# Five instead of four projection blocks of the second mixer multiplied by column quarters inside the first layer's expert phase

**Profiler page.** One profiled execution on the slowest core, in us unless ns is written; L12 is line 12 of the kernel. 1 busy time (PEld: TensorE's weight loads), 2 busy tenths in 40 slices (PEclk: granted clock), 3 DMA queues, 4 the chain that ended last, 5 costly groups with the idle time before them and its releaser, 6 DMA issues.

```text
span 1146.5 us, 13954 instructions
## 1 busy us (share of the span) xinstructions
PE 869.9 (76%) x6214; PEld 451.3 (39%) x6214; DVE 219.6 (19%) x490; ACT 125.9 (11%) x325; POOL 23.5 (2%) x38
## 2 busy tenths in 40 slices
PE   9999996966666656478999999888665576575654
PEld 8867553422121212245666646443222222232312
DVE  3844221111011000011216634110001010101002
ACT  1312110000000001001102422000000000000002
POOL 1000000100000000000003000000000000000000
PEclk9999998988797888889999999898889979889888
DMA  9964689999999999999999338999999999999995
GB/s 357 427 270 147 245 345 428 421 429 428 428 428 428 426 428 428 428 427 428 426 426 402 153 118 325 421 427 427 426 429 428 427 428 426 428 429 428 426 426 236
DMA packets 33887, 441.63 MB, mean 385 GB/s; under 512 B 5920, under 2 KB 6048, under 8 KB 7072
## 3 DMA queue, kind: packets, MB, share of 16 engines
q1 hardware_dynamic: 32624, 440.13, 91.4%
q10 hardware_dynamic: 1200, 0.56, 0.2%
HBM read 439.63 MB, written 1.05 MB: 384 GB/s over the span
## 4 chain that ended last, share of the span: by engine, by line
issue 40%; PE 34%; DMA 23%; DVE 2%; ACT 0%; POOL 0%; POOLq 0%
DMA ring<-in_moe_slots 23%; PE bank L1005 5%; PE bank L830 5%; PE bank L929 4%; PE bank L976 3%; PE bank L1057 3%; PE bank L990 2%; PE bank L962 1%; PE bank L1245 1%; PE bank L1185 1%; PE bank L1190 1%; PE bank L782 1%; PE bank L841 1%; PE bank L1051 1%; PE bank L848 1%
## 5 line engine op out<-in xcount | busy, mean ns | idle before, releaser
L1005 PE MATMUL bank<-ring,arena 128*32 128x512 f32 x2016 | 295.9, 724 | 162.6 <-DMA ring<-in_moe_slots 150.7
L1005 PEld LDWEIGHTS bank<-ring,arena 128*32 128x32 f32 x2016 | 63.0, 122 | 355.2 <-DMA ring<-in_moe_slots 204.9
L976 PE MATMUL bank<-ring,arena 128*32 128x256 f32 x1280 | 81.4, 400 | 25.0 <-DMA ring<-in_moe_slots 20.9
L1922 DVE TENSOR_TENSOR arena<-bank,cols 128x512 f32<-128x512 f32 x32 | 22.1, 692 | 332.2 <-PE bank L962 332.2
L962 PEld LDWEIGHTS bank<-arena,xs 128*128 128x128 f32 x512 | 62.2, 199 | 31.6 <-issue 31.2
L990 PE MATMUL bank<-arena 128*128 128x256 f32 x256 | 71.1, 406 | 0.0
L962 PE MATMUL bank<-arena,xs 128*128 128x128 f32 x512 | 67.8, 288 | 1.8 <-DVE arena L1935 1.2
L976 PE MATMUL bank<-ring,hx 128*32 128x256 f32 x640 | 45.9, 437 | 29.5 <-DMA ring<-in_moe_slots 28.2
L1421 ACT ACTIVATE arena<-bank 128x512 f32<-128x512 f32 x16 | 9.6, 597 | 510.9 <-PE bank L1005 510.9
L976 PEld LDWEIGHTS bank<-ring,arena 128*32 128x32 f32 x1280 | 39.7, 114 | 64.1 <-DMA ring<-in_moe_slots 26.8
L830 PE MATMUL bank<-hx,ring 128*128 128x256 f32 x256 | 56.6, 380 | 0.0
(11 more groups left out here) (263 smaller groups left out, 626.5 us busy)
## 6 DMA issues: line engine op xcount, KB each, us to landing
ring<-in_moe_slots SPq DMA_DIRECT2D x186, 2048.0 KB, 40.4
ring<-in_mixer_slots SPq DMA_DIRECT2D x15, 2048.0 KB, 22.0
arena<-in_moe_slots SPq DMA_DIRECT2D x4, 2048.0 KB, 9.9
hx<-in_moe_slots SPq DMA_DIRECT2D x2, 2048.0 KB, 7.7
ring<-in_mixer_slots SPq DMA_DIRECT2D x2, 1024.0 KB, 8.9
xs<-in_x_turned SPq DMA_DIRECT2D x2, 512.0 KB, 4.5
hx<-in_x SPq DMA_DIRECT2D x2, 512.0 KB, 8.4
out<-xs SPq DMA_DIRECT2D x2, 512.0 KB, 3.1
```

The costliest lines, as they stand in the source:

```text
L976: ins = pe.matmul(y[e * CAP:(e + 1) * CAP, 0:QUARTER], turned[:, f, e * CAP:(e + 1) * CAP], w[:, e, f, :], start=(f == 0), stop=(f == FT - ...
L1005: ins = pe.matmul(hy[half][e * CAP:(e + 1) * CAP, :], xg[buf][:, n, e * CAP:(e + 1) * CAP], slot_e(step)[:, e, half * HALF:(half + 1) * HALF],
L1922: dve.tensor_tensor(xg[buf][:, part * GH:(part + 1) * GH, :], gather_ps[part][:, :].rearrange("p (k c) -> p k c", k=GH), cols[:, at:at + G ...
```

**Old kernel.**

| | before |
|---|---|
| median of 3 runs | 1147.15 us |
| span of the profiled execution | 1146.5 us |
| TensorE matmul busy | 869.9 us (76%) |
| VectorE busy | 219.6 us (19%) |
| ScalarE busy | 125.9 us (11%) |
| read from HBM | 439.63 MB, 384 GB/s over the span |

**Computes.**

```python
def rms_norm(x, g):
    y = x * lax.rsqrt(jnp.mean(x * x, axis=-1, keepdims=True) + RMS_EPS)
    return y * g

def diff_attention(xn, w_qkv, w_o, lq1, lk1, lq2, lk2, norm_g, lambda_init):
    q, k, v = jnp.split(xn @ w_qkv, [DIFF_WIDTH, 2 * DIFF_WIDTH], axis=-1)   # 1024 x 3072
    # q, k: 8 heads x 2 x 64; v: 8 heads x 128
    lam = exp(sum(lq1 * lk1)) - exp(sum(lq2 * lk2)) + lambda_init
    scores = einsum(q, k) * scale - slopes * dist
    probs = softmax(where(allowed, scores, -inf))
    diff = probs[:, :, 0] - lam * probs[:, :, 1]
    out = rms_norm(einsum(diff, v), norm_g) * (1.0 - lambda_init)
    return out.reshape(B, S, DIFF_WIDTH) @ w_o

def hierarchical_moe(xn, ...):
    # top-1 group of 4, top-2 experts of its 8; gates: rows x 32
    for e in range(N_EXPERTS):
        h = t @ w_up[e]                                  # 1024 x 1024
        h = silu(h[:, :512]) * h[:, 512:]
        y = y + gates[:, e:e + 1] * (h @ w_down[e])      # 512 x 1024

def reference(x, ...):
    for layer in range(2):
        h = h + mixer[layer](rms_norm(h, norm_mix_g[layer]), ...)
        h = h + hierarchical_moe(rms_norm(h, norm_ffn_g[layer]), ...)
    return rms_norm(h, final_norm_g)
```

**Patch.** Block 4 (the upper half of q) is loaded one down step later, and a fifth block (the upper half of k) is loaded ahead of the second down step of column quarter 2. Its quarters 0 to 2 are multiplied in pieces between the late down steps, its last quarter in the attention, as block 4's is. The upper half of v, not that of k, becomes block 3. In the attention the half blocks of k are gone; the two row tiles of v's upper half are filled in earlier, as A and B; P2 and P3 are the last quarters of k. GpSimd multiplies four partial results, not two, with the roots; VectorE adds four last quarters, not two.

```diff
--- before.py
+++ after.py
@@ -54,10 +54,10 @@
 
 EXTRAS = (MIX_STEPS + 7, MIX_STEPS + 8, MIX_STEPS + 11)
 QUARTER = D // 4
-CHUNKS = [(0, 0), (1, 0), (2, 0), (1, 1), (0, 1), (2, 1)]
+CHUNKS = [(0, 0), (1, 0), (2, 0), (2, 1), (0, 1), (1, 1)]
 NQ = D // QUARTER
 DEFER = (7, 1)
-EARLY = {0: (1, 0), 1: (1, 1), 2: (1, 2), 4: (1, 4)}
+EARLY = {0: (1, 0), 1: (1, 1), 2: (1, 2), 4: (1, 5), 5: (2, 1)}
 
 
 def is_extra(step):
@@ -188,10 +188,9 @@
 
 
 
-ATTEND = ("S0 S1 P0 A0 A1 T0 S2 V0 B0 T1 S3 V1 B1 T2 S4 P1 V2 C0 T3 S5 V3 C1 T4 QA S6 E0 MA E1 V4 TA T5 DA S7 V5 "
-          "O0 T6 O1 V6 T7 V7 O2 O3").split()
-HALVES = {"A": "dk2", "B": "dk3", "C": "dv2", "E": "dv3"}
-PIECES = ["dq2", "dq3"]
+ATTEND = ("S0 S1 P0 P2 A0 T0 S2 V0 A1 T1 S3 V1 B0 T2 S4 V2 B1 P1 T3 S5 P3 V3 T4 QA S6 MA V4 TA T5 DA S7 V5 O0 T6 O1 "
+          "V6 T7 V7 O2 O3").split()
+PIECES = ["dq2", "dq3", "dk2", "dk3", "dv2", "dv3"]
 
 
 def attend_fills():
@@ -206,8 +205,9 @@
             yield f"dt{x[1]}"
         elif x[0] == "P":
             yield PIECES[int(x[1])]
-        elif x[0] in HALVES:
-            yield HALVES[x[0]] if x[1] == "0" else f"end {HALVES[x[0]]}"
+        elif x[0] in "AB":
+            name = PIECES[4 + (x[0] == "B")]
+            yield name if x[1] == "0" else f"end {name}"
 
 
 
@@ -219,7 +219,7 @@
     + list(attend_fills()) + ["dy2", "dy3", "end mix1.2", "norm3.0", "norm3.1", "end mix1.3", "router1", "norm3.2",
                               "norm3.3", "rank1", "total1"]
 )
-HELD = ("mix1.2", "mix1.3", "dk2", "dk3", "dv2", "dv3")
+HELD = ("mix1.2", "mix1.3", "dv2", "dv3")
 
 
 def assign():
@@ -735,10 +735,11 @@
                 pool.tensor_tensor(xT[:, half * GH:(half + 1) * GH, :], raw[:, half * GH:(half + 1) * GH, :],
                                    spread_roots[1].unsqueeze(1).broadcast_to([P, GH, S]), ALU.mult)\
                     .then_inc(xT_scaled, 1)
-            for i in range(2):
-                late_wait_read(pool, ("part", NQ - 2, 4, i))
-            for i in range(2):
-                v = part_of_chunk(4, i).rearrange("p (a s) -> p a s", a=2)
+            for c in (4, 5):
+                for i in range(2):
+                    late_wait_read(pool, ("part", NQ - 2, c, i))
+            for c, i in ((4, 0), (5, 0), (4, 1), (5, 1)):
+                v = part_of_chunk(c, i).rearrange("p (a s) -> p a s", a=2)
                 pool.tensor_tensor(v, v, spread_roots[1].unsqueeze(1).broadcast_to([P, 2, S]), ALU.mult)\
                     .then_inc(partly_rooted, 1)
             for half in range(2):
@@ -1164,31 +1165,23 @@
 
             def last_part(i):
                 name = PIECES[i]
-                w = slot_k(s1 + 4)
+                w = slot_k(s1 + 4 + i // 2)
                 wait_free(pe, name)
                 for a in range(2):
                     for k in (KT - 2, KT - 1):
-                        n = (2 * i + a) * P
+                        n = (2 * (i % 2) + a) * P
                         ins = pe.matmul(bank_of(name)[:, a * S:(a + 1) * S], w[:, k, n:n + P], xT[:, k, :],
                                         start=(k == KT - 2), stop=(k == KT - 1))
                 full(ins, name)
 
-            def half_chunk(name, part):
-                kind, i = name[:2], int(name[2:]) % 2
-                step = s1 + (5 if kind == "dv" else 3)
-                bank, w = bank_of(name), slot_k(step)
+            def half_chunk(i, part):
+                name = PIECES[4 + i]
                 if part == 0:
-                    wait_slot(pe, step)
+                    wait_slot(pe, s1 + 3)
                     wait_free(pe, name)
-                if kind == "dv":
-                    for k in range(part * GH, (part + 1) * GH):
-                        ins = pe.matmul(bank[:, :], xT[:, k, i * P:(i + 1) * P], w[:, k, :],
-                                        start=(k == 0), stop=(k == KT - 1))
-                else:
-                    n = (2 * i + part) * P
-                    for k in range(KT):
-                        ins = pe.matmul(bank[:, part * S:(part + 1) * S], w[:, k, n:n + P], xT[:, k, :],
-                                        start=(k == 0), stop=(k == KT - 1))
+                for k in range(part * GH, (part + 1) * GH):
+                    ins = pe.matmul(bank_of(name)[:, :], xT[:, k, i * P:(i + 1) * P], slot_k(s1 + 3)[:, k, :],
+                                    start=(k == 0), stop=(k == KT - 1))
                 if part == 1:
                     full(ins, name)
 
@@ -1255,8 +1248,8 @@
                     if i == 0:
                         pe.wait_ge(xT_scaled, 2)
                     last_part(i)
-                elif x[0] in HALVES:
-                    half_chunk(HALVES[x[0]], i)
+                elif x[0] in "AB":
+                    half_chunk("AB".index(x[0]), i)
                 elif x[0] == "S":
                     if i in (DH // 2, DH // 2 + 2):
                         copied([f"dq{i // 2}", f"dk{i // 2}"])
@@ -1498,11 +1491,9 @@
             experts(0)
 
             def attend_copy(name):
-                kind, i = name[:2], int(name[2:])
-                if kind == "dv":
+                i = int(name[2:])
+                if name[:2] == "dv":
                     copy_fill(dv[:, i % TT, (i // TT) * HALF:(i // TT + 1) * HALF], name)
-                elif kind == "dk":
-                    copy_fill(pair(dk, i), name)
                 else:
                     wait_full(act, name)
                 if i % 2:
@@ -1534,8 +1525,8 @@
                     head_squares(0)
                 elif x[0] == "P":
                     attend_copy(PIECES[int(x[1])])
-                elif x[0] in HALVES and x[1] == "1":
-                    attend_copy(HALVES[x[0]])
+                elif x in ("A1", "B1"):
+                    attend_copy(PIECES[4 + (x == "B1")])
                 elif x[0] == "S":
                     unit_exp(int(x[1]))
                 elif x[0] == "T" and x != "TA":
@@ -2050,8 +2041,9 @@
 
             def last_part(i):
                 name = PIECES[i]
-                v = part_of_chunk(4, i)
-                dve.wait_ge(partly_rooted, i + 1)
+                c = 4 + i // 2
+                v = part_of_chunk(c, i % 2)
+                dve.wait_ge(partly_rooted, {0: 1, 2: 2, 1: 3, 3: 4}[i])
                 wait_full(dve, name)
                 free(dve.tensor_tensor(v, bank_of(name)[:, :], v, ALU.add), name)
 
@@ -2120,7 +2112,7 @@
                     head_scale(0)
                 elif x == "DA":
                     head_turned(0)
-                elif x[0] == "P":
+                elif x[0] == "P" and int(x[1]) < 4:
                     last_part(int(x[1]))
                 elif x[0] == "S":
                     unit_max(int(x[1]))
@@ -2157,7 +2149,7 @@
         return [w[:, HALF * n:HALF * (n + 1)].reshape(KT, P, HALF).transpose(1, 0, 2).reshape(P, SLOT) for n in order]
 
     mixers = [[halves(a["ab_w_in"][0])] + column_slots(a["ab_w_in"][0], (2, 3, 4, 1, 5)) + column_slots(a["ab_w_out"][0], range(NH)),
-              column_slots(a["diff_w_qkv"][0], (0, 2, 4, 3, 1, 5)) + column_slots(a["diff_w_o"][0], range(NH))]
+              column_slots(a["diff_w_qkv"][0], (0, 2, 4, 5, 1, 3)) + column_slots(a["diff_w_o"][0], range(NH))]
     up = a["moe_w_up"].reshape(LAYERS, NB, EB, KT, P, D).transpose(0, 1, 3, 4, 2, 5)
     down = a["moe_w_down"].reshape(LAYERS, NB, EB, FT, P, NQ, QUARTER).transpose(0, 1, 5, 4, 2, 3, 6)
     moe = [up.reshape(LAYERS, NB, KT, P, SLOT), down.reshape(LAYERS, NB, NQ, P, SLOT)]
```

**Estimate beforehand.** With DMA and TensorE both full in the second half of the late down steps, and the MoE at the DMA's rate, load +4.9, pieces +10.3, attention -10.7 and uncovered waits +7.5 sum to +12: 1159 us, range 1152.5 to 1163.

**Outcome.** Run time went up by 1.7%.

The changed kernel takes 1167.07 us (median of 4, 1166.24 to 1167.56) beside 1147.35 us for the kernel before in the same comparison (median of 4): 19.7 us slower by the medians. The ratio of the runs is 1.0167, 95% interval 1.0155 to 1.0179 (19.2 us). The profiled execution spans 1165.8 us beside 1146.5 us.

The account below looks back on a forecast made before the run.

Parts of the forecast that it names:

- the first half of the sum: Late down steps: the load of block 5, +4.9 us, and the pieces moved there, +10.3 us.
- the second half: Attention: -10.7 us of TensorE work, +7.5 us of waits no longer covered.
- The load, +4.9 us: Second down step of quarter 2: block 5's 2 MB load makes every later down block land 4.9 us later.
- The pieces, +10.3 us: Full TensorE stretch: three more 1.8 us pieces before the last down step (+5.3), three behind (+5.3, less 0.3 hidden).
- The attention, -10.7 + 7.5 us: Attention: loses four half blocks of 3.6 us, gains two pieces (-10.7); waits the half blocks covered return (+7.5).
- the foreseen waits: Attention: 4.7 us at the head norm's turn, 0.8 for the next difference, about 2 at the fifth head's turn.
- The forecast's rival case, 1141.5 us: Late steps have room for all but the 4.9 us load, attention sheds 10.7 us; chance of faster 0.11.

**Why the prediction had the direction right and the size wrong.**

The forecast was 1159 us in a range of 1152.5 to 1163; the kernel took 1167.07. The direction, the stage and the first half of the sum held; the second half was too small.

**The main cause.** The kernel is 19.7 us slower because the change adds 15 us ahead of the attention and the attention, though it has 10.7 us less TensorE work, does not get shorter. Ahead of it, the trace shows the first scores at 633.36 us instead of 618.21 us. In it, the stretch from there to the issue of the held expert blocks takes 68.35 us instead of 65.04 us. From that issue on the DMA sets the pace (busy 0.96 to 0.97 of the time in both kernels) and the shift goes through to the end (464.1 us against 463.3 us).

**The load, +4.9 us: right.** The forecast said that one more 2 MB block in the late down steps delays every later down block by its own transfer, as the DMA is there the later of the two. With that load alone moved there in the kernel before, it took 1152.29 us, 0.42% more (0.25 to 0.59%), the scores started 4.45 us later and the attention kept its 65.1 us.

**The pieces, +10.3 us: right.** The forecast said that six pieces of 1.8 us move into a stretch in which TensorE has no gap: three ahead of the last down step and three behind it. The last down step moved by 10.4 us (forecast 10.2, with the load) and the first scores by 15.15 us (forecast 15.2). In the kernel with block 5 loaded two down steps earlier, which puts three pieces fewer into that stretch ahead of the last down step and one more behind it, the last down step came 4.4 us and the first scores 2.7 us earlier; at 1.76 us a piece, and with the stretch beginning 0.75 us later, the count gives 4.5 and 2.8.

**The attention, -10.7 + 7.5 us: the step that failed.** The forecast said that the removed half blocks give 10.7 us back, and that 7.5 us of it return as waits that nothing covers any more. Measured, the attention came out 3.3 us longer, so about 14 us returned: the term of 7.5 us was too small by 6.5. An estimate from TensorE's rows divides the 14 us so: about 8.2 us are waits (2.59, 1.62 and 4.74, less 0.73 us that TensorE had waited before and no longer does), and about 5.3 us are the same operations at the lower clock, for which the forecast had nothing (3.2 behind the gap of 2.59 us, 2.1 behind that of 4.74).

Of the foreseen waits, the one ahead of the turn of the normed heads came as forecast (4.74 us, forecast 4.7). That of 0.8 us for the next difference did not appear. That at the fifth head's turn was 1.62 us (forecast about 2), but this agreement is in part luck: the piece ahead of it ran at the lower clock and VectorE's addition of it waited 1.38 us, with the fifth head's difference behind it; with the first gap gone that turn waited 2.24 us. So the sum of the waits is near the forecast by luck: the waits that were absent or shorter were made up for by the one of 2.59 us, which was not foreseen. Two things were missed.

First, a wait in VectorE's order. The new order of the attention puts piece P1 (half of q's last quarter) directly ahead of the fourth head's turn. VectorE took its work in the listed order: its addition of P1 waited 3.69 us for a piece that TensorE had only just run, and the fourth head's difference, whose inputs had been there since 653.3 us, stood behind it until 661.3. TensorE then waited 2.59 us for that difference. Before, the piece was listed two units earlier and its addition had no wait. The forecast named no wait at this turn; TensorE's filling ahead of it is as much as before, one piece and one half block. The page "PSUM — Partial Sum Buffer" of the Trainium skill, section "Engine vs sequencer instructions", calls VectorE's queue strictly first in, first out; the trace agrees, with the 3.69 us in which VectorE idled though the inputs of a later operation were there.

Second, TensorE's clock. The forecast priced gaps as idle time only. The granted clock was 0.99 of full speed between 655.0 and 663.2 us and 0.62 on average in the 8.8 us behind that gap, where TensorE ran most of the time at the lower of its two levels (1.2 GHz instead of 2.4 GHz): the scores took 1.66 us instead of 0.93, the piece 3.78 us instead of 1.89. Behind the gap of 4.74 us it fell again (0.72 between 672.0 and 682.9 us), and the turn of eight blocks took 1.97 us instead of 1.04. The Trainium skill, "TensorE: Matmul & The Clock Gate", section "HAM oscillation — how this bites in real kernels", describes waits (there for the DMA) between bursts of matmuls, after which each burst starts at the lower clock. The rows behind the gaps of 2.59 and 4.74 us agree, with the same operations at about twice the time; those behind the gap of 1.62 us do not show it (scores at 0.93 us).

With nothing changed but VectorE's order, the difference ahead of the addition, the kernel took 1162.39 us (ratio to before 1.0125 beside 1.0167): the 2.59 us gap was gone, the clock behind it stayed at 1.00, and the attention took 63.83 us, 4.5 us less. That one order, with what followed from it, was about two thirds of the 6.5 us. With the same work spread over the waits in quarters of a block and the one addition that would have held VectorE up placed behind the difference, the kernel took 1159.27 us (ratio 1.0103) and the attention 61.3 us, 3.8 us less than in the kernel before, while the first scores stayed 14.4 us late. So with the same amount of filling, its place on TensorE and VectorE made 7.1 us of the attention's length.

**The other side.** The forecast's rival case, 1141.5 us, needed the late steps to have room and the attention to shed all of its 10.7 us. Neither happened: the late steps moved the first scores by 15.15 us, and even with the filling spread over the waits the attention gave back only 3.8 us.

**What stays open.** The share of the clock alone in the attention was not measured by itself; the 5.3 us are an estimate from rows. In the kernel with the earlier load the same 2.59 us gap was followed by a shorter slow stretch (3.06 us for the piece, not 3.78), so its price varies. The 0.8 us behind the attention is not explained; over the six kernels the stretch behind it took 462.7 to 464.1 us, with the code there unchanged, so it may be no effect of the change.

**What to carry to other kernels.**

Work that is moved out of a stretch helps only by what was not covering a wait: list for each wait which filling hid it, and count the filling at that place, not its sum. When filling is reordered on one engine, look at each other engine that follows the same list: an operation whose input comes last must not stand ahead of one that the critical engine waits for. A load put ahead of an engine that waits for the DMA, with a full stretch behind it, cost nearly its whole transfer here (4.45 us of 4.9 at the first scores), though the DMA stood idle for some 47 us of the 100 behind it (between 620 and 720 us).

**What the runs showed of the hardware that was not expected.**

- A gap of only 2.59 us in TensorE's work was followed by the low clock (0.62 over 8.8 us); gaps of 2.24 us and 1.65 us in the other kernels were not (scores behind them at 0.93 us), but one of 2.05 us was, which came after gaps of 1.65 and 0.73 us (scores at 1.59 us). The length of the gap alone does not decide it.
- The same gap of 2.59 us in two kernels had a different aftermath: the three transposes right behind it took 0.87 us in one and 0.52 us in the other, where only the scores after them were slow (1.50 us).
- Transposes follow the clock as other matmuls do: eight took 1.04 us at full clock and 1.97 us behind the gap of 4.74 us.
